# Two-layer hybrid attention and MoE block: seven product banks, an earlier slot for weight group E, and all low parts on VectorE

**Profile.** How to read it: one execution, slowest core, us unless ns; L and a number is a source line. 1 busy time by engine, 2 the same in 40 slices (tenths; PEclk the granted TensorE clock), 3 DMA queues, 4 the chain that set the end, 5 groups by cost and what they waited for, 6 DMA issues and landing times.

```text
span 1367.6 us, 27808 instructions
## 1 busy us (share of the span) xinstructions
PE 1073.1 (78%) x11134; PEld 691.7 (51%) x11134; DVE 502.0 (37%) x939; ACT 359.6 (26%) x764; POOL 101.7 (7%) x96
## 2 busy tenths in 40 slices
PE   2688879988896498979989158899984798989880
PEld 0466666544443254545555147796642454545440
DVE  0661313665345132223323464116824222322223
ACT  1431203555412021112111451205731111111111
POOL 2100000000100200000000223420001000000001
PEclk9899989999998699999999667999996899999995
DMA  9977566862655589998997542219006699999953
GB/s 289 294 199 209 193 260 206 316 238 95 193 210 215 209 338 336 399 367 345 389 360 280 183 109 77 63 62 327 29 3 275 260 390 381 390 384 384 388 222 104
DMA packets 89289, 340.87 MB, mean 249 GB/s; under 512 B 13722, under 2 KB 50664, under 8 KB 66662
## 3 DMA queue, kind: packets, MB, share of 16 engines
q1 hardware_dynamic: 61478, 292.98, 58.3%
q0 software_dynamic: 9568, 25.94, 6.0%
q10 hardware_dynamic: 18144, 20.47, 4.7%
HBM read 313.23 MB, written 26.13 MB: 248 GB/s over the span
## 4 chain that ended last, share of the span: by engine, by line
PE 41%; DMA 29%; DVE 12%; issue 6%; ACTq 5%; ACT 4%; POOL 1%; SPq 1%; DVEq 0%; POOLq 0%
DMA big<-hbuf 20%; PE bank L802 9%; PE bank L891 6%; PE bank L938 5%; PE bank L800 5%; ACTq L1316 4%; PE bank L880 3%; DMA ring<-in_w_mod_dram 3%; PE bank L922 3%; PE bank L773 3%; PE bank L755 3%; PE bank L841 2%; DMA h_t<-in_w_up_dram 2%; DMA ring<-in_w_up_dram 2%; PE bank L904 1%
## 5 line engine op out<-in xcount | busy, mean ns | idle before, releaser
L938 PE MATMUL bank<-ring,big 128*32 128x256 f32 x3520 | 250.4, 399 | 8.3 <-DMA h_t<-in_w_up_dram 3.2
L938 PEld LDWEIGHTS bank<-ring,big 128*32 128x32 f32 x3520 | 130.8, 115 | 87.3 <-issue 23.5
L802 PE MATMUL bank<-ring_parts,h_t_parts 128*128 128x384 f32 (+3 forms) x512 | 151.1, 375 | 29.6 <-DVE ring_parts L564 18.1
L1799 DVE COPY big<-big 32x1024 f32 (+1 forms) x78 | 85.6, 1098 | 109.2 <-issue 50.9
L802 PEld LDWEIGHTS bank<-ring_parts,h_t_parts 128*128 128x128 f32 x512 | 101.6, 207 | 43.9 <-issue 29.4
L1809 DVE TENSOR_TENSOR big<-big,bank 64x256 f32<-64x256 f32 x74 | 31.3, 423 | 243.2 <-ACT big L1305 243.2
L922 PE MATMUL bank<-ring,big 128*32 128x256 f32 x1760 | 109.9, 392 | 0.0
L1305 ACT ACT_TABLE_LOAD x37 | 47.5, 1283 | 230.4 <-issue 197.2
L904 PE MATMUL bank<-cst,big 32*128 32x32 f32 x608 | 51.8, 225 | 57.7 <-DVE big L1799 57.6
L802 PE MATMUL bank<-ring_parts 128*128 128x384 f32 (+3 forms) x256 | 95.4, 373 | 0.0
L773 PE MATMUL bank<-cst,h_tok 128*128 128x128 f32 x368 | 57.1, 301 | 46.5 <-ACT h_tok L1113 31.7
(11 more groups left out here) (212 smaller groups left out, 1346.3 us busy)
## 6 DMA issues: line engine op xcount, KB each, us to landing
ring<-in_w_mod_dram SPq DMA_DIRECT2D x24, 2048.0 KB, 9.9
ring<-in_w_gate_dram SPq DMA_DIRECT2D x24, 2048.0 KB, 18.7
ring<-in_w_up_dram SPq DMA_DIRECT2D x24, 2048.0 KB, 16.3
ring<-in_w_down_dram SPq DMA_DIRECT2D x24, 2048.0 KB, 14.1
big<-hbuf ACTq DMA_DIRECT2D x82, 128.0 KB, 11.7
hbuf<-big ACTq DMA_DIRECT2D x296, 32.0 KB, 8.1
ring<-in_w_in_dram SPq DMA_DIRECT2D x6, 1536.0 KB, 9.5
hbuf<-zeros SPq DMA_DIRECT2D x3, 2816.0 KB, 24.4
```

The lines of the kernel that those rows point to most:

```text
L802: mm = pe.matmul(dst[:, lo:n], h[:, k, i * P:(i + 1) * P], w[:, k, lo:n], **flags)
L938: mm = pe.matmul(gu[32 * j:32 * j + 32, 0:256], hgt[:, k, :], w[:, k, 256 * (j % 2):256 * (j % 2) + 256], start=(k == 0), stop=(k == KD - ...
L1799: dve.tensor_copy(hg[0:BLOCK, :].rearrange("r (k p) -> r k p", k=KD), hg_ring[0:BLOCK, at].rearrange(by_row, k=KD)).then_inc(hg_ready[l], 1)
```

**Timings so far.**

- median of 3 runs: 1363.23 us (1362.05 to 1369.77)
- profiled execution: 1369.37 us, span 1367.6 us
- busy: PE, PEld, DVE, ACT, POOL: 1073.1, 691.7, 502.0, 359.6, 101.7 us
- first layer: input products from, attention from, output product from: 52.90, 217.84, 365.74 us
- second layer: input products from, attention from: 790.77, 924.56 us
- one piece of the modulation on PE (L755 x16, at 210.56 us): 1.85 us

**Task.**

```python
for l in range(2):
    mod   = silu(c) @ w_mod[l] + b_mod[l]            # 6 x 1024, for latent tokens
    mod_c = silu(c_ctx) @ w_mod[l] + b_mod[l]        # the same for context tokens
    h  = rms_norm(x, norm_attn[l]) * (1 + sc1) + sh1
    hc = rms_norm(xc, norm_attn[l]) * (1 + csc1) + csh1
    # h @ w_in[l] (1024 x 2560) -> q, k, v of three head groups
    mixed, mixed_c = token_mixers(h, hc, w_in[l], ...)   # neighbourhood, differential, GQA with rope
    x = x + g1 * (mixed @ w_out[l])
    y = hier_moe(...)                                # 16 experts, two per token
    x = x + g2 * y
return rms_norm(x, final_norm)
```

**Patch.** Transposes, F and all other input products rotate over seven banks (0 to 6). The piece of the modulation that stood behind the last product of C is moved: all later pieces move up by one, and the last one stands behind unit 28 of the attention, where it stood behind unit 26. With it the ring's plan changes: E's slot is the one that a piece of the modulation held (the piece behind the first product of B), where it was the slot of C. `LOW_BY_VECTOR` is true for both layers, so the line that GpSimd waits on is not reached. In both layers VectorE and ScalarE do the norm and modulation of tiles 2 and 3 ahead of the GQA rows (`gqa_rows`, `squares`) of tiles 0 and 1, and the low and high parts of D come between rows 0 and rows 1.

```diff
     if kind == "in":
         ks = [i for i, p in enumerate(in_products(0)) if p[0] in "DABCE" and len(p[0]) == 1][1::3]
+
+        del ks[4]
         i = ks.index(n) if n in ks else None
     else:
-        i = 6 + n // 2 if n % 2 == 0 else None
+        i = 5 + n // 2 if n % 2 == 0 else None
...
-    def rotate(key):
-        order.append((key, turn[0] % 6))
+    def rotate(key, of=6):
+        order.append((key, turn[0] % of))
         turn[0] += 1
...
-                    rotate(("tr1", l, t, half))
+                    rotate(("tr1", l, t, half), 7)
...
-                rotate(("F", l, t))
+                rotate(("F", l, t), 7)
         for n, key in enumerate(in_products(l)):
             if key[0] != "F":
-                rotate(key)
+                rotate(key, 7)
...
-        LOW_BY_VECTOR = (True, False)
+        LOW_BY_VECTOR = (True, True)
...
(ScalarE)
-                if l == 0:
-                    for t in range(2, TILES):
-                        stats(t)
-                        squares(t - 2)
-                        modulated(t)
-                    high_parts("D")
-                else:
-                    stats(2)
-                    modulated(2)
-                    stats(3)
-                    squares(0)
-                    high_parts("D")
-                    modulated(3)
-                    squares(1)
+                for t in range(2, TILES):
+                    stats(t)
+                    modulated(t)
+                squares(0)
+                high_parts("D")
+                squares(1)
...
(VectorE)
-                if l == 0:
-                    for t in range(2, TILES):
-                        first_norm(t)
-                        gqa_rows(t - 2)
-                        modulated(t)
-                else:
-                    first_norm(2)
-                    modulated(2)
-                    first_norm(3)
-                    gqa_rows(0)
-                    modulated(3)
-                    gqa_rows(1)
-                if LOW_BY_VECTOR[l]:
-                    low_parts(dve, l, "D")
+                for t in range(2, TILES):
+                    first_norm(t)
+                    modulated(t)
+                gqa_rows(0)
+                low_parts(dve, l, "D")
+                gqa_rows(1)
...
(GpSimd)
                 if not LOW_BY_VECTOR[l]:
-                    for g in IN_ITEMS[1:]:
+
+                    pool.wait_ge(w_split[l], 4)
+                    for g in IN_ITEMS[2:]:
                         low_parts(pool, l, g)
```

**Forecast.** The prediction took TensorE's fixed list, stopped by late split weights and banks not yet emptied, as the bound in the input projections. Gains 8.8 + 2.1 + 2 - 1.5 + 4.8 + 1.7 + 1 = 18.9 us gave 1345 us, range 1337 to 1356.

**Effect.** Change in run time: -1.3%.

The changed kernel took 1350.01 us (median of 4 runs, 1344.84 to 1353.14) against 1365.70 us for the kernel before beside it; the ratio is 0.9865 with a 95% interval of 0.9824 to 0.9907, so 1.35% or 18.4 us of 1365.7 us; the two medians themselves lie 15.7 us apart. Timed again later, it took 1347.29 us against 1366.48 us, ratio 0.9851 (0.9832 to 0.9871). The predicted 1345 us with its range of 1337 to 1356 us holds the result.

A forecast was written before the change was run, and what follows sets the result against it.

The forecast's parts named there:

- E's sooner slot: First layer's input projection: E loads while C is multiplied, so TensorE's longest wait for a split goes, 8.8 us gained.
- The moved piece costs the same in the attention, and 1.5 us come back: First layer's attention: equal TensorE cost there; two units later, it delays the second half of the output weights, 1.5 us lost.
- its way to a slower kernel: VectorE empties second-layer banks late; late output weights and gates cost some 10 us more than E gives: 1372 us, chance 0.04.
- The first product of A 2.1 us sooner in the first layer: First layer's input projection: with seven banks A needs only D's second rope, not the copy, 2.1 us gained.
- Tile 3 modulated ahead of the GQA rows, 2 us in the first layer: First layer's input projection: this order brings the last F product some 2 us forward.
- The second layer's F and A, 4.8 and 1 us: Second layer's input projection: seventh bank lifts F of tile 2 past its wait, 4.8 us gained; A gains 1 us.
- VectorE for the low parts, 1.7 us for B: Second layer's input projection: B's first low half takes VectorE 1.77 us against GpSimd's 3.44 us, 1.7 us gained.

**Why the prediction was right in its sum, and which of its steps failed.**

**The main cause.** The changed kernel was profiled twice, in executions of 1353.1 us (first profile) and 1347.1 us (second). TensorE lost two waits in the input stages. One is that for the weights of group E: from the piece behind C's first product to the first piece of the attention it needs 44.7 us where it needed 58.2 us, and with the moved piece alone the kernel is at 0.992 of the time before. The other is that for banks: with six instead of seven banks the changed kernel takes 1364.2 us where it takes 1347.3 us, with the product of group F for tile 2 stopped for 8.2 us in each layer. Neither is the whole: without the moved piece the change still gives 0.991.

**E's sooner slot: right mechanism, 8.8 us forecast, more measured.** By the prediction E is loaded into a slot that comes free sooner, so that TensorE no longer waits for it. The stretch named above is 13.5 us shorter. 1.85 us of it is the moved piece of the modulation itself, which now stands in the attention. 8.8 us is the wait. Nearly all of the rest, 2.5 us, lies in the products behind the wait. Before, three products of E took 15.21 us at a mean granted clock of 0.82, where three of C, of the same size, took 12.70 us at 1.00:

```profile
172.04:184.74 12.70, 12.70 (x76) 12.45 (x80) 1.25 (x2) 0.00 (x0) 1.16 (x2) 1.00 0.17 69
195.35:210.56 15.21, 15.21 (x76) 14.96 (x80) 3.57 (x5) 0.00 (x0) 0.00 (x0) 0.82 0.71 294
```

These are the kernel before's stretches (length, busy PE, PEld, DVE, ACT, POOL, granted clock, DMA share, GB/s). Of the two levels, 1.2 and 2.4 GHz, the second stretch began at the lower one: its first 3.65 us, right behind the stop, have a granted clock of 0.50, its last 7.56 us one of 1.00. With the piece put back in the changed kernel, and the wait with it, the same products took 15.01 us at 0.84. After the change C and E run as one block at 1.00:

```profile
170.17:195.36 25.19, 25.19 (x148) 24.94 (x152) 6.81 (x8) 2.86 (x2) 1.14 (x2) 1.00 0.55 205
```

The prediction priced a stop at its length; here it cost 11.3 us for 8.8.

**The moved piece costs the same in the attention, and 1.5 us come back: this step failed.** From the first attention piece to the output products of the fourth tile the changed kernel took 187.6 and 188.9 us, against 181.4 us before: 6.2 to 7.5 us come back and not 1.85 us for the piece and 1.5 us. Up to the first output product it is 137.5 us in the second profile, as before, and 140.9 us in the first; over all profiles this part goes from 136.4 to 141.2 us, so no run separates the price of the piece from that spread. Behind the first output product it is 50.1 and 47.9 us, against 43.9 us before: 4.0 to 6.1 us. The prediction looked at the second half of the output weights, and TensorE does wait 1.2 to 1.5 us for them. But what ends last is the rows of gates: the last piece stands two units later, its row is stored (6.75 us), and the load of the gate rows lands 25.4 us after its issue, while 8 MB of expert weights, issued just before, are on their way at over 400 GB/s. The slowest of these loads took 25.5 us before, too, but the loads began at 362.76 us, 3.0 us ahead of the first output product (365.74 us):

```profile
362.76 2.14 POOL L1881 DMA_DIRECT2D rows<-modd  x4 [6.65 <-DMA modd<-rows]
```

Now they begin 1.2 us behind it (353.91 us):

```profile
355.14 2.13 POOL L1867 DMA_DIRECT2D rows<-modd  x4 [6.49 <-DMA modd<-rows]
```

With one piece more at unit 13 of the attention and the last one at unit 26 again, the part behind the first output product is back at 43.9 us and the whole stretch at 180.3 us, though nothing was taken out. So about half of the 13.5 us was handed back in the changed kernel, and 4.1 us with the moved piece alone. The prediction named the late gates only in its way to a slower kernel, with some 10 us more than E gives back.

The Trainium skill, "Trainium Kernel Development and Optimization", section "Key Constraints", states that transfers issued by SyncE, ScalarE and GpSimd run on the same 16 DMA engines and interleave. The trace agrees: rows issued by GpSimd (512 KB each) took up to 25.4 us to land beside SyncE's weights.

**The first product of A 2.1 us sooner in the first layer: right.** The seventh bank was to spare it the wait for a copy. From the piece behind D's second product to A it took 17.97 us after and 19.98 us before. What was not foreseen: in four of five profiles with seven banks and this order, the first products of A and B then ran at a granted clock of 1.00, 5.7 us each, where before they took 8.24 and 7.32 us at 0.67 and 0.77. The fifth, the first profile of the changed kernel, has 8.52 and 7.32 us; the second, of the same program, is one of the four. In all three profiles with six banks A was slower, at 8.24, 8.48 and 7.50 us. So with seven banks this gain comes and goes from execution to execution, and why the clock held in some of them is open.

The Trainium skill, "TensorE: Matmul & The Clock Gate", section "Part 1: The HAM clock gate", states that one and the same kernel shows a different number of matmuls at the lower clock from run to run. The trace agrees, with the 8.52 and 5.75 us of one program.

**Tile 3 modulated ahead of the GQA rows, 2 us in the first layer: failed.** TensorE's stop ahead of the last product of F did not go, it changed its cause. Before it was 1.59 us, for a low part; now it is 2.76 us, until VectorE's add ends that empties the bank of F of tile 0 (77.89 us and 0.69 us long), which the same reorder puts later:

```profile
78.74 0.47 PE L804 MATMUL bank<-ring_parts,h_t_parts 128*128 128x512 f32 x1 [2.76 <-issue]
```

From the first pieces' end to the piece behind D's second product it is 54.2 and 52.5 us in the two profiles of the changed kernel against 53.1 us before, and 58.5 us with six banks. Order and bank are not two gains that add: with six banks the order is a loss. Seven banks with the old order were not run.

**The second layer's F and A, 4.8 and 1 us: right.** The seventh bank was to let F of tile 2 start without waiting for the GQA rows of tile 0. From the second layer's first sum to its first product of A it took 78.3 and 77.2 us after, 83.3 us before. VectorE's add, 3.76 us beside GpSimd's subtraction before, takes 0.69 us. The Trainium skill, "SBUF — State Buffer", section "Who interferes with whom", states that a VectorE instruction with two SBUF inputs contends with a GpSimd instruction that reads SBUF, and that the port pair they share is an exclusive lock. The trace agrees, with 3.76 and 0.69 us for the same add of two SBUF tiles.

**VectorE for the low parts, 1.7 us for B: right for B, and missed for C.** B's first half took 1.77 us instead of 3.44 us. But VectorE takes its work in order, and C's low part stands behind the emptying of B's last bank: TensorE waits 2.5 us there, and the 192 matmuls of C and E take 35.10 us at a granted clock of 0.95 instead of 33.32 us at 1.00. From the first product of A to the attention the changed kernel needs 73.3 us where 70.7 us were needed. With GpSimd making the low parts of A, B, C and E again it is 71.5 us. So 1.7 us were forecast as a gain where 2.4 to 2.6 us were lost, and the second layer's input stage gained 2.4 and 3.7 us in the two profiles, not 7.5 us.

**Why the sum came out: in part by luck.** The forecast of 18.9 us, part by part, beside the two profiles:

| part of the span | forecast, us | measured, us |
|---|---|---|
| first layer's input stage, to the first product of C | 4.1 | 0.8 and 6.8 |
| from there to the first piece in the attention (E's wait, and the piece) | 10.65 | 13.4 and 13.5 |
| attention and output products, to the fourth tile | -3.35 | -7.5 and -6.2 |
| second layer's input stage | 7.5 | 2.4 and 3.7 |
| all four | 18.9 | 9.1 and 17.8 |

The spans differ from the one before by 16.3 and 22.3 us. So 7.2 and 4.5 us lie where the change moves nothing, above all in the experts of the first layer, with 3.5 and 4.2 us. These were as short with the moved piece alone and with everything but the moved piece, and their cause is open. The products behind E's wait, and at times those of A and B, gave more than was forecast; the gate rows, C's low part and tile 3 took more.

**What to carry to other kernels.**

When work moves along an in-order engine, ask for the last thing that hangs on the last piece of it, and how long that takes beside large transfers: here the last piece two units later cost 4 to 6 us through a row of gates. Judge a bank more and a new order together: first work out which reader empties the bank that each product needs, since the order of this change cost 5.4 us in the first layer with six banks. A wait of TensorE is worth more than its length if the products behind it run at the lower clock, and that part differs between executions.

**What the hardware showed that was not expected.**

The granted clock after the same wait differed between two executions of one program (0.65 and 1.00 over the first product of A, 8.52 and 5.75 us), though in the 4.96 us before it TensorE was busy for 1.94 and 1.93 us. In the second profile the clock was 1.00 in that gap too, in the first 0.92:

```profile
109.20:114.16 4.96, 1.93 (x17) 1.48 (x15) 4.09 (x8) 3.13 (x10) 0.00 (x0) 1.00 0.76 273
```

```profile
109.91:114.87 4.96, 1.94 (x16) 1.49 (x14) 4.09 (x8) 3.12 (x10) 0.00 (x0) 0.92 0.78 273
```

The first fence is the second profile of the changed kernel, the second its first profile, columns as above.
